# A hybrid attention and MLP layer on eight cores: one exponential and one mask product over two PSUM banks, a fourth row buffer, and dependency tracking by block

**Profiler page.** The page is one execution under the profiler, slowest core; times in us unless marked ns, Lnnn a source line. Parts: engine busy times, 40 slices in busy tenths (PEclk is TensorE's granted clock), DMA queues, the critical chain, the costliest instruction groups (busy, mean ns, idle before and its releaser), DMA issues.

```text
span 1670.2 us, 29980 instructions; the slowest of 8 cores (1652.5 to 1670.2 us)
## 1 busy us (share of the span) xinstructions
PE 1579.8 (95%) x10000; PEld 770.2 (46%) x10000; DVE 939.7 (56%) x1525; ACT 747.5 (45%) x1481; POOL 59.5 (4%) x103
## 2 busy tenths in 40 slices
PE   4897799899999999999999999999999989999997
PEld 2454444454455444544455444544455434544443
DVE  4657456555575556656376556656465536546334
ACT  3425724456255534555255534555355623455112
POOL 1000000000000000000000000000000000000000
PEclk9997699999999999999999999999999999999999
DMA  9999999996657485656766484646753483336332
GB/s 216 246 188 203 181 175 198 203 183 202 203 149 183 137 216 163 183 157 187 194 141 193 123 226 151 184 157 199 205 190 108 146 241 119 142 114 187 131 148 101
DMA packets 111188, 291.13 MB, mean 174 GB/s; under 512 B 48320, under 2 KB 70080, under 8 KB 88384
## 3 DMA queue, kind: packets, MB, share of 16 engines
q1 hardware_dynamic: 79248, 225.68, 45.5%
q0 software_dynamic: 31792, 63.54, 20.5%
HBM read 278.09 MB, written 39.85 MB: 190 GB/s over the span
## 4 chain that ended last, share of the span: by engine, by line
PE 82%; DMA 7%; DVE 4%; ACT 3%; issue 3%; SPq 1%; ACTq 0%; DVEq 0%; POOL 0%; POOLq 0%
PE mm L460 29%; PE mm L897 26%; PE ob L710 8%; PE sc L460 6%; PE sc L685 4%; PE sc L830 3%; DMA ring<-wscratch 3%; PE ob L460 2%; DMA h2T<-hb 2%; PE ob L830 2%; PE mm L830 2%; DMA ring<-w_in 1%; PE tp L425 1%; ACT tmp L401 1%; ACT P L689 1%
## 5 line engine op out<-in xcount | busy, mean ns | idle before, releaser
L897 PE MATMUL mm<-ring,aT 128*128 128x512 bf16 x2048 | 481.4, 381 | 13.7 <-DMA ring<-wscratch 8.9
L460 PE MATMUL mm<-h2T,ring 128*128 128x512 bf16 x2080 | 488.7, 380 | 2.3 <-ACT yT L792 1.2
L689 ACT ACTIVATE P<-sc 128x512 bf16<-128x512 f32 x480 | 260.3, 597 | 238.6 <-PE sc L685 232.6
L878 DVE TENSOR_TENSOR aT<-tmp 128x512 bf16<-128x512 f32 x256 | 177.1, 692 | 245.5 <-ACT tmp L877 244.2
L897 PEld LDWEIGHTS mm<-ring,aT 128*128 128x128 bf16 x2048 | 193.8, 98 | 229.1 <-issue 33.8
L460 PEld LDWEIGHTS mm<-h2T,ring 128*128 128x128 bf16 x2080 | 195.1, 98 | 206.4 <-issue 8.8
L877 ACT ACTIVATE tmp<-mm 128x512 f32<-128x512 f32 x256 | 153.0, 597 | 300.1 <-PE mm L460 286.4
L902 DVE TENSOR_TENSOR x<-x,mm 128x512 f32<-128x512 f32 x256 | 175.8, 687 | 173.8 <-PE mm L897 168.3
L694 DVE TENSOR_TENSOR P<-P,E 128x512 bf16<-128x512 bf16 x448 | 183.4, 423 | 58.1 <-ACT P L689 50.6
L710 PE MATMUL ob<-P,Vd 128*128 128x128 bf16 x1792 | 177.4, 228 | 14.5 <-DVE P L694 9.6
L710 PEld LDWEIGHTS ob<-P,Vd 128*128 128x128 bf16 x1792 | 121.6, 101 | 82.9 <-issue 23.3
(11 more groups left out here) (103 smaller groups left out, 1073.4 us busy)
## 6 DMA issues: line engine op xcount, KB each, us to landing
ring<-wscratch SPq DMA_DIRECT2D x173, 1024.0 KB, 7.3
wscratch<-w_ff POOLq DMA_DIRECT2D x16, 1024.0 KB, 68.3
out<-x POOLq DMA_DIRECT2D x32, 512.0 KB, 6.7
x<-xh SPq DMA_DIRECT2D x28, 512.0 KB, 19.6
xa<-xh POOLq DMA_DIRECT2D x20, 512.0 KB, 6.4
x<-xh POOLq DMA_DIRECT2D x20, 512.0 KB, 12.1
Vd<-Vd SPq DMA_DIRECT2D x33, 192.0 KB, 6.6
xa<-xh SPq DMA_DIRECT2D x12, 512.0 KB, 15.6
```

The lines of the kernel that those rows point to most:

```text
L460: T.op("pe", lambda: nc.tensor.matmul(out_ap, lhsT=l, rhs=r, start=(i == 0), stop=(i == n - 1)), reads=reads, writes=[b_out], mark=(i == n ...
L689: T.op("act", lambda: nc.scalar.activation(out=P_[:], in_=s_, func=AF.Exp, bias=bt.get("bias", 0.0)), reads=[bs_], writes=[bP_])
L878: T.op("dve", lambda: nc.vector.tensor_tensor(out=aT[:, fl, :], in0=rt[:], in1=rt[:], op=ALU.mult), reads=[brt], writes=[b_aT[fl]])
L897: T.op("pe", lambda: nc.tensor.matmul(m_[:], lhsT=aT[:, fl, tc * 128:(tc + 1) * 128], rhs=rhs, start=(fl == 0), stop=(fl == 7)), reads=[b_ ...
```

**Starting point.**

| | before |
|---|---|
| time, median of 3 runs | 1663.06 us (1662.49 to 1668.69) |
| the profiled execution's own time | 1671.43 us |
| its span on the slowest core (core 1) | 1670.2 us |
| spans of the eight cores | 1652.5 to 1670.2 us |
| PE busy | 1579.8 us (95%) |
| DVE busy | 939.7 us (56%) |
| ACT busy | 747.5 us (45%) |
| chain that ended last | PE 82%, DMA 7%, DVE 4%, ACT 3%, issue 3% |
| ACT Square 128x1024 (L401), mean of one | 1056 ns |
| PE's wait for `QA` (L575) between 400 and 1560 us: core 1, 3, 4 | 11.0, 6.7, 6.0 us |

**Task.**

```python
def dilated_window_attention(q, k, v, window, dilation, slopes):
    # query t attends to t, t-d, ... >= t-window, in residue subsequences, blocks of 128
    s = jnp.einsum('nhbqd,nhbkd->nhbqk', qb, kb).astype(jnp.float32) * (Dh ** -0.5)
    bias = -slopes[:, None, None, None] * (dilation * rel).astype(jnp.float32)  # ALiBi
    s = jnp.where(valid, s + bias, -jnp.inf)
    m = jnp.max(s, axis=-1, keepdims=True)
    p = jnp.exp(s - m)
    den = jnp.sum(p, axis=-1, keepdims=True)
    o = jnp.einsum('nhbqk,nhbkd->nhbqd', (p / den).astype(v.dtype), vb)
    ...

def reference(x, mem, ...):          # x (4, 8192, 1024), mem (4, 256, 1024)
    h = rmsnorm(x, g_mix[i])
    proj = h @ w_in[i]                                   # (B, S, 2048)
    q, k, v, u, qm = jnp.split(proj, [512, 1024, 1536, 1792], axis=-1)
    # A) 8 heads, windows (128,1), (512,4), (2048,16), merged by softmax denominators
    # B) trailing means over 2/4/8/16 tokens minus the token, times w_pool, times pool_scale
    # C) 4 heads of cross-attention to the 256 memory tokens
    y = jnp.concatenate([y_attn, y_pool, y_mem], axis=-1)
    x = x + y @ w_out[i]
    h2 = rmsnorm(x, g_ffn[i])
    a = jax.nn.relu(h2 @ w_ff1[i])                       # (B, S, 4096)
    x = x + (a * a) @ w_ff2[i]
    return rmsnorm(x, g_final)
```

**Modification.** The two score banks of a pair, and the two `mm` banks, become one PSUM tensor of two banks, and the P tiles of a pair one SBUF tensor. Where both heads of a pair have the same bias (all key blocks but `dl` = 3), one ACTIVATE covers 128x1024; for the key blocks `dl` = 0, 1, 2 and 4 one VectorE product covers both heads as well, while the products with `E1` stay two. There are four row buffers instead of three. `h2T` is tracked in four blocks of 128 tokens as well, so that a DMA transpose waits only for its own block. The norm of row chunk 3, which stood behind the first transpose (group 2 of `stage_B`), now stands ahead of it (group 1).

```diff
--- before.py
+++ after.py
@@ -20,7 +20,7 @@
 NRING = 4
 KSLOTS = 5
 NTMP = 3
-NHB = 3
+NHB = 4
 NX1 = 7
 
 P_KVM = 0
@@ -210,8 +210,10 @@
         b_hT = Buf("hT")
         h2T = sb("h2T", [128, 8, TOK], BF16)
         b_h2T = Buf("h2T")
+        b_h2Tc = [Buf(f"h2T{i}") for i in range(4)]
         NPB = 4
-        Pbuf = [sb(f"P{i}", [128, 4, 128], BF16) for i in range(NPB)]
+        P2 = [sb(f"P{i}", [128, 2, 4, 128], BF16) for i in range(NPB // 2)]
+        Pbuf = [P2[i // 2][:, i % 2, :, :] for i in range(NPB)]
         b_P = [Buf(f"P{i}") for i in range(NPB)]
         gb_mix = sb("gb_mix", [128, D], F32)
         gb_ffn = sb("gb_ffn", [128, D], F32)
@@ -229,11 +231,14 @@
         stat = sb("stat", [128, 3, 8], F32)
         b_stat = [Buf(f"stat{i}") for i in range(8)]
 
-        mm = [psum(f"mm{i}", [128, 512], F32) for i in range(2)]
+        mm2 = psum("mm", [128, 2, 512], F32)
+        mm = [mm2[:, i, :] for i in range(2)]
         b_mm = [Buf(f"mm{i}") for i in range(2)]
-        scb = [psum(f"sc{i}", [128, 4, 128], F32) for i in range(2)]
+        sc2 = psum("sc", [128, 2, 512], F32)
         b_sc = [Buf(f"sc{i}") for i in range(2)]
-        scb = [t_[:] for t_ in scb] + [m_[:].rearrange("p (a b) -> p a b", a=4) for m_ in mm]
+        scb = [sc2[:, i, :].rearrange("p (a b) -> p a b", a=4) for i in range(2)]
+        scb += [m_.rearrange("p (a b) -> p a b", a=4) for m_ in mm]
+        scp = [sc2[:].rearrange("p a b -> p (a b)"), mm2[:].rearrange("p a b -> p (a b)")]
         b_sc = b_sc + b_mm
         ob = [psum(f"ob{i}", [128, 4, 128], F32) for i in range(3)]
         b_ob = [Buf(f"ob{i}") for i in range(3)]
@@ -426,18 +431,18 @@
                                                        ident[:]),
                      reads=[b_hb, b_id], writes=[b_tp], mark=(k == 7))
             T.op("dve", lambda: nc.vector.tensor_copy(out=dst3, in_=tp[:].rearrange("p (k t) -> p k t", k=8)),
-                 reads=[b_tp], writes=[b_dst])
+                 reads=[b_tp], writes=b_dst)
 
         tr_sem = [dsem(f"trsem{i}") for i in range(NHB)]
 
         def dma_transpose_to(hb, b_hb, dst3, b_dst):
             i = [k for k in range(NHB) if b_hbs[k] is b_hb][0]
-            T._pre("sp", [b_hb], [b_dst])
+            T._pre("sp", [b_hb], b_dst)
             ins = nc.sync.dma_start_transpose(out=dst3, in_=hb[:])
             T.ninst["sp"] += 1
             tr_sem[i].val += 16
             ins.then_inc(tr_sem[i].sem, 16)
-            T._post((tr_sem[i].sem, tr_sem[i].val, "dma"), [b_hb], [b_dst])
+            T._post((tr_sem[i].sem, tr_sem[i].val, "dma"), [b_hb], b_dst)
 
         def next_tmp():
             i = cnt["tmp"] % NTMP
@@ -473,7 +478,7 @@
 
         def mem_pe(c):
             h_, bh_ = mem_st[c]
-            transpose_to(h_, bh_, aT[:, :, c * 128:(c + 1) * 128], b_aT[0])
+            transpose_to(h_, bh_, aT[:, :, c * 128:(c + 1) * 128], [b_aT[0]])
 
         def mem_phase():
             pk = kvm_piece.rearrange("p (k c) -> p k c", k=8)
@@ -518,7 +523,7 @@
             h_, bh_ = a_hb.pop((j, c))
             hd, b_hd = hbuf(j)
             tr = dma_transpose_to if j >= NHALO + 3 else transpose_to
-            tr(h_, bh_, hd[:, :, c * 128:(c + 1) * 128], b_hd)
+            tr(h_, bh_, hd[:, :, c * 128:(c + 1) * 128], [b_hd])
 
         def stage_A_chunk(j, c):
             stage_A_elem(j, c)
@@ -629,7 +634,7 @@
                     batches.append(dict(qk=qk, qk_reads=[b_KT[slot], b_Q],
                                         bias=(-32.0 * 16.0 * SLOPES[h] if dl == 3 else 0.0),
                                         mask=E16[:, h, (0, 1, 2, 2, 3)[dl], :].unsqueeze(1).to_broadcast([128, 4, 128]),
-                                        meng="dve",
+                                        meng="dve", m2=(h, (0, 1, 2, 2, 3)[dl]),
                                         pv=pv, pv_reads=[b_Vd4[slot]], obank=h % 3,
                                         first=(dl == 0), last=False, post=None))
                 for bt in range(2):
@@ -675,6 +680,8 @@
                     cnt["P"] += 1
                     bt["P"] = (Pbuf[pi], b_P[pi])
                     fr.append((bt, scb[si], b_sc[si]))
+                both = bts[0].get("bias", 0.0) == bts[1].get("bias", 0.0)
+                assert si % 2 == 1 and pi % 2 == 1
                 n = len(bts[0]["qk"])
                 for i in range(n):
                     for bt, s_, bs_ in fr:
@@ -684,10 +691,22 @@
                             o2 = o2.rearrange("p (a b) -> p a b", a=r.shape[1])
                         T.op("pe", lambda: nc.tensor.matmul(o2, lhsT=l, rhs=r, start=True, stop=True),
                              reads=bt["qk_reads"], writes=[bs_], mark=(i == n - 1))
+                pp = P2[pi // 2]
+                if both:
+                    T.op("act", lambda: nc.scalar.activation(out=pp[:].rearrange("p a b c -> p (a b c)"), in_=scp[si // 2],
+                                                             func=AF.Exp, bias=bts[0].get("bias", 0.0)),
+                         reads=[f[2] for f in fr], writes=[bt["P"][1] for bt in bts])
+                if both and "m2" in bts[0]:
+                    h, e = bts[0]["m2"]
+                    T.op("dve", lambda: nc.vector.tensor_tensor(
+                        out=pp[:], in0=pp[:], in1=E16[:, h:h + 2, e, :].unsqueeze(2).to_broadcast([128, 2, 4, 128]),
+                        op=ALU.mult), reads=[b_E], writes=[bt["P"][1] for bt in bts])
+                    return
                 for bt, s_, bs_ in fr:
                     P_, bP_ = bt["P"]
-                    T.op("act", lambda: nc.scalar.activation(out=P_[:], in_=s_, func=AF.Exp, bias=bt.get("bias", 0.0)),
-                         reads=[bs_], writes=[bP_])
+                    if not both:
+                        T.op("act", lambda: nc.scalar.activation(out=P_[:], in_=s_, func=AF.Exp, bias=bt.get("bias", 0.0)),
+                             reads=[bs_], writes=[bP_])
                     if bt["mask"] is not None:
                         m = bt["mask"]
                         Pv = P_[:].rearrange("p (a b) q -> p a b q", a=2) if len(m.shape) == 4 else P_[:]
@@ -812,7 +831,8 @@
         def stage_J_pe(j, tc):
             h_, bh_ = j_hb.pop(tc)
             tr = dma_transpose_to if NHALO + 2 <= j < NT - 1 else transpose_to
-            tr(h_, bh_, h2T[:, :, tc * 128:(tc + 1) * 128], b_h2T)
+            bd = [b_h2Tc[tc]] if tr is dma_transpose_to else [b_h2T, b_h2Tc[tc]]
+            tr(h_, bh_, h2T[:, :, tc * 128:(tc + 1) * 128], bd)
 
         def load_x1(j, tc):
             xt, bx, sem = x1s(j, tc)[:3]
@@ -872,7 +892,7 @@
                 pk = piece[:].rearrange("p (k c) -> p k c", k=8)
                 c0 = (fl % 4) * 128
                 m_, bm_ = next_mm()
-                mm_group(m_[:], bm_, [(pk[:, k, c0:c0 + 128], h2T[:, k, :]) for k in range(8)], [b_piece, b_h2T])
+                mm_group(m_[:], bm_, [(pk[:, k, c0:c0 + 128], h2T[:, k, :]) for k in range(8)], [b_piece] + b_h2Tc)
                 rt, brt = next_tmp()
                 T.op("act", lambda: nc.scalar.activation(out=rt[:], in_=m_[:], func=AF.Relu), reads=[bm_], writes=[brt])
                 T.op("dve", lambda: nc.vector.tensor_tensor(out=aT[:, fl, :], in0=rt[:], in1=rt[:], op=ALU.mult),
@@ -979,7 +999,7 @@
             if own:
                 gh = None
                 if j > NHALO:
-                    gh = {1: lambda: stage_J_pe(j - 1, 0), 2: lambda: stage_J_end(j - 1, 3), 4: lambda: stage_J_pe(j - 1, 1),
+                    gh = {1: lambda: (stage_J_end(j - 1, 3), stage_J_pe(j - 1, 0)), 4: lambda: stage_J_pe(j - 1, 1),
                           6: lambda: stage_J_pe(j - 1, 2), 8: lambda: stage_J_pe(j - 1, 3)}
                 if j == NHALO:
                     ring_issue()
```

**Estimate beforehand.** The prediction took TensorE to bound the kernel (busy 95% of the span, 82% of the chain). It summed 9 us from transposes, 2 from the first own stage and 1 from less clock loss to 1651 us, range 1641 to 1662.

**Effect.** New time over old: 0.995, so faster.

The changed kernel took 1658.13 us (median of 7 runs; 1656.22 at the lowest), the kernel before 1667.95 us beside it; ratio 0.995, 95% interval 0.9937 to 0.9963. The medians include one disturbed execution on each side (1798.54 and 1901.63 us), which the ratio leaves out; by the ratio the gain is 8.3 us, by the medians 9.8.

The account below looks back on a forecast made before the run.

Parts of the forecast that it names:

- the row buffers and the tracking: Input projection: with four buffers and blockwise tracking VectorE no longer waits for transposes; some 14 us on core 1, 9 in sum.
- less clock loss: Behind the longest transpose stall: granted clock 0.58 over 8 us, at most 3.4 us lost, about twice; 1 us gained.
- the merging: First own stage, attention without MLP: 0.14 us saved per pair, 28 pairs, 4 us at most; 0 to 3, 2 summed.
- The slack: Landing of the transposes: they no longer wait for one another, but the MLP reads them only some 50 us later.
- The steady slots: Seven stages with attention interleaved with the MLP: TensorE never waits for a P tile, so merging's savings are off the path.
- strongest way to be slower: Two score banks: QK products wait for one long exponential, delaying ReLU evictions; 0.1 us at 224 pairs, 22 us; 1676 us.

**Why the prediction was right in direction and too large.**

The forecast was 1651 us, 12 us or 0.73% less than 1663.06: 9 us from the row buffers and the tracking, 1 from less clock loss, 2 from the merging. The kernel took 1658.13 us against 1667.95 measured beside it, ratio 0.995: faster by 0.5% (0.37 to 0.63%). The time lies in the stated range of 1641 to 1662 us.

**The main cause of the gain is the fourth row buffer.** Before, VectorE stood still five times, 30 to 39 us in all on each core, because the norm of row chunk 3 needed a buffer that a DMA transpose issued just before had not yet read; the evictions of the input projection stood behind it in VectorE's order and TensorE ran out of PSUM banks, 5.5 to 11.0 us in all, and then ran at a lower granted clock for a while (0.58 over the 8 us behind the longest stall). With nothing but the fourth buffer added (and plain copies in place of the transposes, on both sides) the six slots behind the second own tile went from 1110.6 to 1100.1 us on the mean of the cores and the ratio of the times to the kernel before was 0.9939. The prediction named this mechanism and gave it 9 us plus 1 for the clock; measured 10.5 us. That step was right in kind and in size. The parts of the size fit less well: TensorE's wait for the evictions was 7.7 us on the mean of the cores, and on core 1, where the prediction expected some 14 us, the six slots gave 16.0, of which 9.8 were idle time and 6.2 the same matmuls running faster. So the clock was put too low. The forecast also had the clock in its 9 us and added 1 for it once more; that the sum of the two came out is in part luck.

**Blockwise tracking and the earlier norm.** The prediction named the tracking beside the fourth buffer as the larger term, and said that the transposes' waiting for each other cost nothing, as the MLP reads them some 50 us later. The two parts gave next to nothing: with them as well, and all exponentials and products separate, the six slots took 1099.9 us against 1100.1 with the buffer alone. The slack was misread. On core 1 of the kernel before the MLP's first read of `h2T` came 8.6 to 13.5 us after the last transpose was issued, and 27 to 35 us after the first. With the fourth buffer alone, and copies still waiting for one another, TensorE waited for one of them on one core of eight, 1.1 us.

**The step that failed is the merged exponential and product in the first own stage.** The prediction gave 2 us of gain (0 to 3), from 0.14 us saved at each of 28 pairs. The saving per pair is there (597 + 597 against 1021 ns, 0.17 us), but it is not what TensorE waits for. TensorE waits for the first head's P tile, which is ready later: 0.60 + 0.42 = 1.02 us behind the scores when separate, 1.02 + 0.69 = 1.71 us when merged. The stage got longer, 68.4 to 71.7 us on the mean of the cores; with the merging alone taken out of the changed kernel (copies on both sides) it went from 71.6 to 68.7, and TensorE's waits for P tiles from 17.1 to 11.1. The prediction had seen the later P and set the saving above it without working the two out against each other. A longer hold on the score banks is not the cause: with the exponentials separate and only the product merged the stage still took 71.5 us, with only the exponential merged 71.0, and in no trace did a QK product wait for an exponential.

**The steady slots.** The prediction had the merging off the path there and put it at nothing, since TensorE never waits for a P tile in those slots. That is so in every trace, with the merging too, but the cost came by another tile: 1101.6 us for six slots with the merging and 1099.9 without it, 0.3 us a slot. The same amount is in one wait: TensorE waited 4.1 instead of 2.3 us in all for squared ReLUs, mean of the cores. In the slot looked at it was 0.48 instead of 0.23 us for the last square of an MLP quarter, which stands on VectorE behind the longer product. Which of the two merged operations is the worse for it stays open: each alone cost about as much as both. The prediction's strongest way to be slower was QK products waiting for the long exponential and ReLU evictions held up behind it, at 0.1 us for each of 224 pairs, 22 us. The first half of it did not occur in any trace; late squares of the ReLU did, at under 2 us. (Merged pairs beside the MLP are 196, 28 in each of seven slots.)

**What it came to at the end.** Over these stretches the changes sum to 10.5 less 2.9 less 1.7, 5.9 us, on the mean of the cores; with copies the mean span fell by 5.5, from 1658.8 to 1653.3 us. The changed kernel itself gained 8.3 by the ratio on its slowest core, and 10.6 in the mean span of the two profiled executions, of which 4.5 lie in the slot behind the first own stage, where TensorE's wait for weights differs from execution to execution; no experiment gives that part a cause. The times do not show the merging's cost: the ratios with it and without it are 0.9942 and 0.9938, with intervals of 0.002 on either side. In the place of the forecast's 2 us of gain the stages show a loss of 2.9 and 1.7 us.

**The base.** Of the 7 us between 1651 and 1658.13, 5 are where the forecast started: the kernel before took 1667.95 us (median of 7) when measured beside the changed one, not the 1663.06 us of the first three runs. The other 2 us have the direction of the merging's loss, but they are no larger than the interval of the ratio, 2.2 us either way, so they are not shown to be its.

**What to carry to other kernels.**

When an engine that evicts PSUM also fills a small ring of buffers that a DMA empties, count what is in flight in the DMA queue ahead of that transfer: one more buffer of 2 KB per partition was worth 10 us here. That VectorE was busy for only 56% of the span made its 39 us of waiting look harmless. Look for the wait of the off-path engine whose end coincides with TensorE's longest idle piece.

Merging two short operations into one saved 0.15 to 0.17 us of engine time here, but made the first result 0.69 us later. Before merging, work out both numbers for the consumer: it pays where the engine itself is the limit, and not where the consumer waits for the first half.

**What the runs showed of the hardware.**

A DMA from SBUF to SBUF issued on the SP queue behind large loads landed late in these traces: the first transpose of the tile took 14.7 us to land, when the queue had issued weight pieces of 1 MB from 1326.50 us on, while the median of the tile's four was 4.2 us. In the four tiles before it on core 1 the longest took 9.0 to 12.5 us, the median 5.1 to 5.7. A plain copy of the same size behaved alike (13.4 us at the longest, 4.4 median, slowest core). The Trainium skill, "DMA: Bandwidth & Descriptors", section "Queues, rings and completion order", says that each DMA engine takes the descriptors of one ring in order; the late landing agrees with that, and no run here took the loads away to show it.

TensorE's granted clock fell from its upper level (2.4 GHz) toward the lower (1.2 GHz) after a stall of 5.57 us: 0.58 over the 8 us from 1364 us, and 16 matmuls took 6.49 us on the chain where 16 others took 3.45. So that stall of 5.6 us cost about 8.6, an estimate from these three figures.

One ACTIVATE over two neighbouring PSUM banks (128x1024, float32 in) took 1021 ns, 173 ns less than two of 597 ns over one bank each.
